# Partition sums of the conditioning: transposes and a VectorE reduction in place of one-column products

**Trace summary.** How to read it: one execution, slowest core, us unless ns; L and a number is a source line. 1 busy time by engine, 2 the same in 40 slices (tenths; PEclk the granted TensorE clock), 3 DMA queues, 4 the chain that set the end, 5 groups by cost and what they waited for, 6 DMA issues and landing times.

```text
span 2220.2 us, 32332 instructions
## 1 busy us (share of the span) xinstructions
PE 2170.0 (98%) x10240; PEld 1796.3 (81%) x10240; DVE 1509.0 (68%) x1884; ACT 1078.0 (49%) x1449; POOL 133.5 (6%) x233
## 2 busy tenths in 40 slices
PE   8999999999999999999989999999999999999998
PEld 7888887888788888888867778878888887888876
DVE  7996788788896887767675354556545655655656
ACT  6545655555334554355477355454434433433433
POOL 3110001000110000100000000000000000000000
PEclk9999999999999999999989999999999999999999
DMA  9887087888896888978745341547666665766652
GB/s 338 294 261 234 2 301 226 263 278 268 264 300 222 263 276 282 321 221 256 228 133 182 99 158 48 173 159 268 212 194 228 223 195 183 244 191 210 226 173 103
DMA packets 277677, 482.85 MB, mean 217 GB/s; under 512 B 25996, under 2 KB 118484, under 8 KB 276256
## 3 DMA queue, kind: packets, MB, share of 16 engines
q1 hardware_dynamic: 247168, 367.22, 50.5%
q0 software_dynamic: 30192, 113.72, 16.7%
q10 hardware_dynamic: 176, 0.08, 0.0%
HBM read 478.81 MB, written 2.11 MB: 217 GB/s over the span
## 4 chain that ended last, share of the span: by engine, by line
PE 94%; ACT 2%; DVE 2%; issue 1%; DMA 0%; POOL 0%; ACTq 0%; DVEq 0%; POOLq 0%
PE G L1769 28%; PE G L1771 28%; PE G L1770 28%; PE T L2035 1%; PE T L2149 1%; PE T L1842 1%; PE T L1956 1%; PE T L1800 1%; PE G L1936 1%; PE G L2129 1%; ACT w_hi L578 1%; ACT junk L524 0%; PE T L1981 0%; DVE w_lo L1052 0%; PE T L1983 0%
## 5 line engine op out<-in xcount | busy, mean ns | idle before, releaser
L1052 DVE TENSOR_TENSOR w_lo<-raw,w_hi 128x1024 fp32r<-128x1024 f32 x696 | 839.5, 1217 | 462.1 <-ACT w_hi L578 459.7
L578 ACT ACTIVATE w_hi<-raw 128x1024 fp32r<-128x1024 f32 x696 | 732.3, 1055 | 849.8 <-PE G L1771 844.1
L1769 PE MATMUL G<-w_hi,h_hi 128*128 128x512 f32 (+1 forms) x1904 | 749.9, 394 | 7.9 <-issue 4.2
L1771 PE MATMUL G<-w_hi,h_lo 128*128 128x512 f32 (+1 forms) x1904 | 742.1, 390 | 0.0
L1770 PE MATMUL G<-w_lo,h_hi 128*128 128x512 f32 (+1 forms) x1904 | 741.8, 390 | 0.0
L1769 PEld LDWEIGHTS G<-w_hi,h_hi 128*128 128x128 f32 x1904 | 360.1, 189 | 82.5 <-issue 7.8
L1771 PEld LDWEIGHTS G<-w_hi,h_lo 128*128 128x128 f32 x1904 | 359.8, 189 | 74.8
L1770 PEld LDWEIGHTS G<-w_lo,h_hi 128*128 128x128 f32 x1904 | 360.4, 189 | 71.6
L1769 PE MATMUL G<-w_hi,a_hi 128*128 128x512 f32 x880 | 347.4, 395 | 2.2 <-issue 1.1
L1771 PE MATMUL G<-w_hi,a_lo 128*128 128x512 f32 x880 | 345.1, 392 | 0.0
L1770 PE MATMUL G<-w_lo,a_hi 128*128 128x512 f32 x880 | 345.0, 392 | 0.0
(11 more groups left out here) (273 smaller groups left out, 1225.9 us busy)
## 6 DMA issues: line engine op xcount, KB each, us to landing
ada_w<-in_w_ada POOLq DMA_DIRECT2D x192, 512.0 KB, 5.0
raw<-in_w_up SPq DMA_DIRECT2D x352, 256.0 KB, 4.5
raw<-in_w_mlp_up SPq DMA_DIRECT2D x256, 256.0 KB, 2.9
raw<-in_w_mlp_down SPq DMA_DIRECT2D x256, 256.0 KB, 3.4
raw<-in_w_in SPq DMA_DIRECT2D x208, 256.0 KB, 4.0
raw<-in_w_down SPq DMA_DIRECT2D x176, 256.0 KB, 4.8
raw<-in_w_out SPq DMA_DIRECT2D x128, 256.0 KB, 3.8
raw<-in_w_in SPq DMA_DIRECT2D x16, 136.0 KB, 3.5
```

The lines of the kernel that those rows point to most:

```text
L578: act.activation(w_hi[:, s % 4, :, 0:width], raw[:, s % 8, :, 0:width], ACT.Copy).then_inc(hi_ready, 1)
L1052: dve.tensor_tensor(w_lo[:, s % 4, :, 0:width], raw[:, s % 8, :, 0:width], w_hi[:, s % 4, :, 0:width].bitcast(F32), ALU.subtract).then_inc ...
L1769: pe.matmul(out, ah, wh, start=f, stop=False)
L1771: mm = pe.matmul(out, al, wh, start=False, stop=l)
```

**Starting point.**

- time, median of 3 runs: 2223.4 us (2220.48 to 2223.8)
- time of the profiled execution: 2221.93 us
- its span: 2220.2 us
- PE (TensorE) busy: 2170.0 us, 98%
- DVE (VectorE) busy: 1509.0 us, 68%
- ACT (ScalarE) busy: 1078.0 us, 49%
- chain that ended last: PE 94%, ACT 2%, DVE 2%
- of it, the one-column products (L1842): 1%
- granted TensorE clock, mean: 0.982
- DMA: 482.85 MB, mean 217 GB/s

**Computes.**

```python
def ada_modulation(cond, w, b):
    m = jax.nn.silu(cond) @ w + b            # w: 2048 x (6 * 2048)
    return jnp.split(m[..., None, :], N_MOD, axis=-1)

def second_block(x, c, ctx, c_ctx, ..., w_ada, b_ada, ...):
    sh_a, sc_a, g_a, sh_m, sc_m, g_m = ada_modulation(c, w_ada[layer], b_ada[layer])
    csh_a, csc_a, cg_a, csh_m, csc_m, cg_m = ada_modulation(c_ctx, w_ada[layer], b_ada[layer])
    h = modulate(rms_norm(x, norm_attn_w[layer]), sh_a, sc_a)
    ...
```

**Change tried.** The sums of the five accumulators no longer go through one-column products. Each is done in two halves, ahead of the fourth and the sixth step of a chunk: eight transposes of 128x128 put a half into banks 2 and 3 of T, and VectorE reduces them along the free axis. Both columns of the third part are summed at different places. The sums of the very first part (`first_sum`) are as before.

```diff
+ADA_SUMS = ((1, 0), (2, 0), (2, 1), (3, 0), (4, 0))
...
-        pool.wait_ge(ada_col, 4)
+        pool.wait_ge(ada_col, 5)
         load_row(a["post_ffn_g"])
         ada(9)
-        pool.wait_ge(ada_col, 5)
+        pool.wait_ge(ada_col, 6)
...
-        def ada_finish(q):
-
-            dve.wait_ge(ada_summed, q + 2)
-            part, bufs = ADA_ORDER[q]
-            dve.tensor_tensor(adac[:, part, :], T[:, 3, 0:KT], bada[:, KT * part:KT * part + KT], ALU.add)
-            if len(bufs) == 2:
-                dve.tensor_tensor(adac[:, 6 + part, :], T[:, 3, KT:2 * KT], bada[:, KT * part:KT * part + KT], ALU.add)
-            dve.memset(ones_again[:], 1.0).then_inc(ada_col, 1)
-            dve.wait_ge(ada_col, q + 1)
+        def ada_fold(v, half):
+
+            q, c = ADA_SUMS[v]
+            part = ADA_ORDER[q][0]
+            col = adac[:, part + 6 * c, 8 * half:8 * half + 8]
+            dve.wait_ge(ada_turned, 2 * v + half + 1)
+            dve.tensor_reduce(col, T[:, 2:4, :].rearrange("p a (t n) -> p (a t) n", n=P), AX_X, ALU.add).then_inc(ada_folded, 1)
+            if half:
+                dve.wait_ge(ada_folded, 2 * v + 2)
+                link(dve.tensor_tensor(adac[:, part + 6 * c, :], adac[:, part + 6 * c, :], bada[:, KT * part:KT * part + KT], ALU.add))
+                dve.memset(ones_again[:], 1.0).then_inc(ada_col, 1)
+                dve.wait_ge(ada_col, v + 2)
...
         def body(...):
             for k in range(k0, n):
                 lo(s + 3 + k, d)
+                if fold is not None and k in (3, 5):
+                    ada_fold(fold, k // 5)
...
-        for g, n, run_up, run_down, fin_up, fin_down in (("a", 8, 4, 5, None, 1), ("b", 8, 7, 8, 2, 3),
-                                                         ("c", 6, 9, None, None, 4)):
+        for g, n, run_up, run_down, fold_up, fold_down in (("a", 8, 4, 5, None, {1: 0}), ("b", 8, 7, 8, 1, {1: 2, 2: 3}),
+                                                           ("c", 6, 9, None, None, {0: 4})):
...
         def steps(...):
             for k in range(k0, k1):
+                if fold is not None and k in (3, 5):
+                    ada_turn(fold, k // 5)
                 step(s + k, parity, acts, STEPK * k, k == 0, k == per - 1, ready(k), d, width)
...
-        def ada_sum(q):
-
-            pe.wait_ge(ada_used, ADA_END[q])
-            if q >= 1:
-                pe.wait_ge(ada_col, q)
-            for c in range(len(accs(q))):
-                ada_part(q, c, T[:, 3, KT * c:KT * c + KT])
+        def ada_turn(v, half):
+
+            q, c = ADA_SUMS[v]
+            if half == 0:
+                pe.wait_ge(ada_used, ADA_END[q])
+                pe.wait_ge(ada_col, v + 1)
+            else:
+                pe.wait_ge(ada_folded, 2 * v + 1)
+            for t in range(8):
+                mm = pe.transpose(T[:, 2 + t // 4, (t % 4) * P:(t % 4 + 1) * P], accs(q)[c][:, half, t * P:t * P + P], ident)
+            mm.then_inc(ada_turned, 1)
```

More of the change, by code:

```diff
@@ L253, in build @@
         sem("ada_used"), sem("ada_summed"), sem("ada_col"), sem("ada_zero"), sem("first_read"))
+    ada_turned, ada_folded = sem("ada_turned"), sem("ada_folded")
     squared, mean_ready, root_ready, rstd_ready = sem("squared"), sem("mean_ready"), sem("root_ready"), sem("rstd_ready")
@@ L1392, in _, with body @@
         begin(2 * FIRST_LOAD["up1a"], residual, lambda q: low("up1", q, gains[:, PRE_FFN:], h_hi, h_lo))
-        def body(s, d=0, post=None, n=8, adas=(), k0=0):
+        def body(s, d=0, post=None, n=8, adas=(), k0=0, fold=None):
             adas = list(adas)
@@ L1498, in _ @@
             begun = {"a": [(3, 0), (3, 1)], "b": [(6, 0), (6, 1)], "c": []}[g]
-            body(s0, adas=begun + [(run_up, k) for k in range(first)], k0=5 if g == "a" else 0)
-            if fin_up is not None:
-                ada_finish(fin_up)
+            body(s0, adas=begun + [(run_up, k) for k in range(first)], k0=5 if g == "a" else 0, fold=fold_up)
             if g == "a":
@@ L1520, in _ @@
                     body(s0 + per * c, 0, post1(u0 + n - 1, tile - 2, 2 * n - 2) if c == 0 else None, per,
-                         adas=[(run_down, 4 * c + k) for k in range(4)] if run_down is not None else ())
+                         adas=[(run_down, 4 * c + k) for k in range(4)] if run_down is not None else (), fold=fold_down.get(c))
                 if n == 8 or c < 3:
                     down_evac(c, s0 + per * c + per)
-                if c == 0 and fin_down is not None:
-                    ada_finish(fin_down)
         for b in range(NB):
@@ L1772, in step, with steps @@
             mm.then_inc(step_done, 1)
-        def steps(s, k0, k1, parity, acts, ready, e=None, d=0, de=0, per=8, width=N):
+        def steps(s, k0, k1, parity, acts, ready, e=None, d=0, de=0, per=8, width=N, fold=None):
             if k0 == 0 and e is not None and not (isinstance(e, int) and e <= 0):
@@ L1837, in last_steps @@
                     mm.then_inc(block_done, 1)
[L1839 to L1845, removed]
-        def ada_sum(q):
-            pe.wait_ge(ada_used, ADA_END[q])
-            if q >= 1:
-                pe.wait_ge(ada_col, q)
-            for c in range(len(accs(q))):
-                ada_part(q, c, T[:, 3, KT * c:KT * c + KT])
+        def ada_turn(v, half):
[8 more added lines that the diff above has]
+            mm.then_inc(ada_turned, 1)
         def first_sum(c):
             pe.wait_ge(ada_used, ADA_END[0])
-            ada_part(0, c, G[:, 3, 0:KT] if c else T[:, 3, 0:KT])
+            out = G[:, 3, 0:KT] if c else T[:, 3, 0:KT]
+            for t in range(KT):
+                mm = pe.matmul(out[:, t:t + 1], accs(0)[c][:, t // 8, (t % 8) * P:(t % 8 + 1) * P], ones_col[:], start=True, stop=True)
+            mm.then_inc(ada_summed, 1)
         def keep_busy(n):
@@ L2036, in turn_up @@
             mm.then_inc(turned, 1)
-        for g, n, fin_up, fin_down in (("a", 8, None, 1), ("b", 8, 2, 3), ("c", 6, None, 4)):
+        for g, n, fold_up, fold_down in (("a", 8, None, {1: 0}), ("b", 8, 1, {1: 2, 2: 3}), ("c", 6, None, {0: 4})):
             s0, e0, u0, r = 2 * FIRST_LOAD["up1" + g], FIRST_EVAC["up1" + g], UP0["up1" + g], prepped("up1")
@@ L2044, in ready, with up_pair @@
                 return a_ready, u0 + k + 1
-            def up_pair(s, e, u, d, de, du, tail=False, finish=None, begun=2):
+            def up_pair(s, e, u, d, de, du, tail=False, fold=None, begun=2):
                 for c in range(2):
-                    steps(s + 8 * c, 2 if c else begun, 8, c, H, r, d=d)
+                    steps(s + 8 * c, 2 if c else begun, 8, c, H, r, d=d, fold=None if c else fold)
                     if tail and c == 1:
@@ L2054, in up_pair @@
                     turn_up(u + c, e + 2 * c + 2, d, du, de)
-                    if c == 0 and finish is not None:
-                        ada_sum(finish)
             if g == "a":
                 begin("up1", x, s0, 0, r)
-                up_pair(s0, e0, u0, 0, 0, 0, finish=fin_up, begun=3)
+                up_pair(s0, e0, u0, 0, 0, 0, fold=fold_up, begun=3)
             else:
                 steps(s0, 0, 2, 0, H, r, e0 - 2)
-                up_pair(s0, e0, u0, 0, 0, 0, finish=fin_up)
+                up_pair(s0, e0, u0, 0, 0, 0, fold=fold_up)
             with pe.Fori(0, n // 2 - 2) as i:
@@ L2067, in _ @@
             for c in range(4):
-                steps(sd + per * c, 2 if c == 0 else 0, 4 if n == 6 and c == 3 else per, c % 2, A, ready, ed + 2 * (c - 1), per=per)
+                steps(sd + per * c, 2 if c == 0 else 0, 4 if n == 6 and c == 3 else per, c % 2, A, ready, ed + 2 * (c - 1), per=per,
+                      fold=fold_down.get(c))
                 if n == 6 and c == 3:
                     last_steps(sd + 22, A[0], 8, ready)
-                if c == 0 and fin_down is not None:
-                    ada_sum(fin_down)
                 if c == 1 and g == "c":
-                    pe.wait_ge(ada_col, 5)
+                    pe.wait_ge(ada_col, 6)
                     pe.transpose(T[0:KT, 3, 0:P], adac[:, 2, :], ident).then_inc(g_turned, 1)
```

**After the run.** The edit hardly moved the run time (-0.36%).

| | before | after |
|---|---|---|
| time, median of 9 runs each | 2223.4 us (2214.49 to 2231.32) | 2215.28 us (2211.78 to 2218.18) |
| ratio | | 0.9964, 95% interval 0.9949 to 0.9980 |
| time of the profiled execution | 2221.93 us | 2211.78 us |
| its span | 2220.2 us | 2210.1 us |

The kernel is 8 us faster (0.4%); 17 us were forecast, and the time lies just above the forecast range. The page of the kernel after: the span, busy time by engine, and the chain that ended last.

The account below looks back on a forecast made before the run. TensorE was taken to set the pace: 31 us of one-column sums removed, about 9 us of transposes added, 22 us net, less 5 us of waits for VectorE, gives 17 us gained, or 2206 us (range 2199 to 2214 us).

Parts of the forecast that it names:

- The one-column sums cost TensorE 31 us with the half-clock stretches behind them.: On TensorE's path, four sums cost 4.2 + 2.8, 9.8 + 2.3, 3.5 + 1.7 and 4.1 + 2.8 us, together 31 us.
- the 15 records read as 0.43 us apart: Behind the first sum, 15 TensorE records at half clock were said to start 0.43 us apart, in place of 0.23.
- the 5.7 us at half clock: After the first sum, TensorE's granted clock was said to be 0.50 (1.2 GHz) for 5.7 us.
- Ten groups of eight transposes cost 0.8 us each, and the clock stays up.: On TensorE, each new group pushes the next product back 0.8 us at full clock; ten groups cost about 9 us.
- Ten reductions of 1.25 us.: On VectorE, the change adds ten reductions of 128x1024, estimated at 1.25 us each.
- Around the first sum TensorE would wait for w_lo or the fold by 3 to 6 us.: At the first sum VectorE isn't free; without the pause and with 2.5 us of reductions added, TensorE waits 3 to 6 us.
- 1 us for all other sums.: At the other sums 1 us more was allowed, VectorE being busy 17 to 18 us in 22 in most stages.
- The rival: each of the ten folds stops TensorE for over 2 us, and the clock falls behind it.: Folds behind late conversions in VectorE's order give back all the gain, about 2230 us; slower by over 0.2%: chance 0.03.
- Nothing outside these stages was in the sum.: The forecast counted only the stages where the change acts, with TensorE busy all through; net gain 17 us.
- without any give-back: On TensorE's path, the net of sums removed and transposes added: 22 us less, before 5 us is taken off for waits.

**Why the kernel gained half of what was forecast, and most of that elsewhere.**

The main cause of the small gain: TensorE's second group of transposes of a sum waits for VectorE's reduction of the first group, since both use the same two PSUM banks, and in VectorE's order that reduction stands behind conversions and behind products that wait for w_ada tiles. At the first and at the third sum this stopped TensorE for 5.4 and 6.6 us, and the clock fell behind both. With the second half of each sum two steps later, and nothing else changed, the kernel took 2203.2 us, a ratio of 0.9919 to the kernel before, against 0.9964 and 0.9961 for the change as made. Behind that lies a bound for any way of summing, with w_ada tiles that come as they do: with no sums at all it took 2198.4 us, a ratio of 0.9900.

The 8 us that were gained came for the most part from elsewhere. The stretch of the kernel that holds all sums took 654.2 us before, and 649.7, 654.1 and 652.3 us in three profiles of the new sums (two of the change as made, one with waits added ahead of TensorE's program). The old sums took 651.8 us in a second profile, with such waits added, so no gain in the stretch is clear of the scatter. The part behind it, which the change doesn't touch, took 1005.5 us before and 998.7 in both profiles of the change: before, TensorE stopped for 3.9 us on leaving a loop, with half clock behind. The stop isn't tied to the old sums: with 101 idle waits ahead of TensorE's program, which shift its code and delay its start by 5.4 us, the old kernel had none, and its part behind took 998.1 us. It took 2217.0 us in all, and less the delay some 2211.6 us, an estimate that is no slower than the changed kernel's 2215.3 us. The old kernel with short w_ada tiles, whose TensorE program is unchanged, has the stop (2.8 us). So where the code lies is the likely cause; no run tells it from the shift in time.

- *The one-column sums cost TensorE 31 us with the half-clock stretches behind them.* The size holds for TensorE's own path (of the 15 records read as 0.43 us apart, 13 are such products; the 5.7 us at half clock stand), not as a gain to be had: with the sums left out the stretch gained 18.7 us, since TensorE then waited 2 to 3 us at a time for VectorE's conversions, which the pauses had hidden.
- *Ten groups of eight transposes cost 0.8 us each, and the clock stays up.* Right: 0.79 us at a group where nothing is waited for. At the last sum, where no wait opened, the stretch lost 5.7 us against 5.3 by this sum. With the second half later and short w_ada tiles (128 of 1024 columns loaded) together, no half clock is seen from the end of group a's "up" chunks to the end of group c's, with eight groups of transposes there. The Trainium skill ("TensorE: Matmul & The Clock Gate", What's actually happening) tells of two states of the array's clock, 1.2 and 2.4 GHz. The trace agrees: the products start 0.43 us apart behind a wait or a one-column sum, and 0.23 us apart otherwise, with little between.
- *Ten reductions of 1.25 us.* Right in size (1.218 us each).
- *Around the first sum TensorE would wait for w_lo or the fold by 3 to 6 us.* Right in place and mechanism, too small: 5.4 us for the fold, 2.4 us of small waits there (1.8 us before) and the half clock behind, and the stretch that holds the first two sums gained 6.5 us in place of 15.9, so it gave back 9.4.
- *1 us for all other sums.* This is the step that failed. It rested on VectorE being busy for only 17 to 18 us of 22 in the other stages. The stretch with the third and the fourth sum was to lose 2.0 us and grew by 7.7. VectorE's idle time there wasn't free time. In the kernel before it was busy for 16.9 of the 22 us from 860 us on, and 4.61 of the rest were one wait for a w_ada tile in the middle of its order. After the change such waits of 4.61 and 3.56 us (and 0.64 us in two more) stood ahead of the conversion and the reduction, and TensorE stopped for 6.6 us. With short tiles (128 of 1024 columns loaded) VectorE's wait there was 0.59 us, and TensorE's was gone. The Trainium skill ("TensorE: Matmul & The Clock Gate", Architectural detail: the array is 16× 32×32, not 1× 128×128) says that VectorE's queue is strictly first in, first out; this trace agrees, as the reduction started at 882.43 us though its transposes had ended near 871.7.
- *The rival: each of the ten folds stops TensorE for over 2 us, and the clock falls behind it.* This mechanism came true at two of the ten groups.
- *Nothing outside these stages was in the sum.* 4 to 7 us of gain came from there (3.9 us of the stop and the half clock behind it), and made the result look closer to the forecast than it was. That was luck.

With the late second half and short tiles together the changed kernel took 2192.3 us, a ratio of 0.9861, and its stretch 632.0 us. That is 22 us less than the kernel before, as worked out without any give-back, but a part of it is the short tiles' own: the old kernel with them took 2214.1 us, a ratio of 0.9968, and its stretch 649.6 us. With short tiles in both the new sums win 17.6 us there. So the forecast of the work on TensorE was nearly sound, and that of what VectorE's order does with it was not. Two things stay open: how the give-back around the first sum divides between small waits for w_lo and the half clock (the two profiles of the change took 283.5 and 286.7 us for the first stretch), and what makes the stop on leaving the loop: shifting the changed kernel's code by 153 waits didn't bring it about.

**What to carry to other kernels.**

When an engine at the limit is to wait for a result of another one within a few steps, ask where that result stands in the other's order, and what the instructions ahead of it wait for; a low busy share says nothing on that. A pause of the limiting engine is also time in which the others catch up, so leaving it out wins less than its length; a run without the pause and without its replacement gives the bound (here 19 of 31 us in the stretch concerned). Two halves that share a buffer can be placed further apart: two steps more were worth 10 to 12 us here. And look where a small gain lies before crediting it to the change: a stretch of the trace that the diff doesn't touch should keep its length.

**What the runs showed of the hardware.**

- In the "down" chunks of the first MLP, a wait of 5.2 to 7.0 us at otherwise dense work lowered the clock each time, for three to nine products. Waits of 2.3 to 2.9 us did so four times in five (seven or eight products); behind that of 2.55 us, in the kernel with the second half later, it stayed up. In the kernel before, the one-column block of the third call, 3.6 us long with weight loads all the time, lowered it as well (seven products of 0.63 us behind it).
- On leaving one loop TensorE stood for 3.9 us in the kernel before (2.8 us with short tiles in it), with seven to thirteen products at half clock behind. In all eight other profiles it was 0.2 us at most, among them the old sums with the code shifted by 101 waits. In the two kernels with the stop the part from the second block's first scores to the end took 1005.5 and 1002.9 us, in all others 997.7 to 998.7 us.
- 101 more waits on a value that TensorE's first product waited for anyway delayed that product by 5.4 us, 153 of them by 8.1 us: 53 ns each.
- With the second half later, the two longest waits put down to "issue" were real dependences: TensorE's first product started 0.10 us after the end of the conversion that it needed, both times.
